# Streaming weight chunks of one k-tile through twice as many staging buffers

**Trace summary.** One profiled execution on the slowest core, in us unless ns is written; L12 is line 12 of the kernel. 1 busy time (PEld: TensorE's weight loads), 2 busy tenths in 40 slices (PEclk: granted clock), 3 DMA queues, 4 the chain that ended last, 5 costly groups with the idle time before them and its releaser, 6 DMA issues.

```text
span 820.8 us, 11545 instructions; the slowest of 8 cores (808.2 to 820.8 us)
## 1 busy us (share of the span) xinstructions
PE 652.3 (79%) x3658; PEld 322.4 (39%) x3658; DVE 478.7 (58%) x872; ACT 383.7 (47%) x735; POOL 39.1 (5%) x112
## 2 busy tenths in 40 slices
PE   0636677767999999999998734169999999999985
PEld 0312343323555545445554312025444444444431
DVE  2442875745666666666666652146756666675663
ACT  1535443323555555555555532344544554554441
POOL 0000000000000000000000000011111111111110
PEclk9966697876999999999999877579999999999997
DMA  8789436664420000000001557600100010010001
GB/s 247 190 252 279 151 102 181 203 206 155 154 104 1 1 1 1 1 1 2 1 1 52 174 165 244 210 26 1 52 27 26 35 44 26 27 51 28 26 29 74
DMA packets 42286, 72.94 MB, mean 89 GB/s; under 512 B 3276, under 2 KB 20706, under 8 KB 42227
## 3 DMA queue, kind: packets, MB, share of 16 engines
q1 hardware_dynamic: 42227, 72.21, 28.1%
HBM read 53.86 MB, written 18.35 MB: 88 GB/s over the span
## 4 chain that ended last, share of the span: by engine, by line
PE 30%; DVE 21%; DMA 18%; issue 13%; ACT 13%; POOL 2%; SPq 1%; DVEq 1%; ACTq 0%; POOLq 0%
PE ps L560 25%; DMA main<-gla_w_in 5%; DMA sts<-main 4%; DVE main L751 3%; DMA main<-cmlp_w_in 2%; ACT main L745 2%; DMA main<-st 2%; DMA main<-cmlp_w_out 2%; DVE main L1071 2%; DVE main L977 2%; ACT L647 2%; DVE main L1056 2%; DVE main L1008 2%; DMA main<-gla_w_out 2%; PE ps L540 2%
## 5 line engine op out<-in xcount | busy, mean ns | idle before, releaser
L560 PE MATMUL ps<-main 128*128 128x512 bf16 x2176 | 520.0, 396 | 36.9 <-DVE main L430 12.4
L560 PEld LDWEIGHTS ps<-main 128*128 128x128 bf16 x2176 | 213.3, 101 | 310.9 <-issue 93.4
L540 PE MATMUL ps<-main 128*128 128x128 bf16 x544 | 44.3, 228 | 57.3 <-ACT main L955 33.0
L440 ACT ACTIVATE main<-main 128x512 bf16<-128x512 f32 x56 | 37.4, 715 | 64.3 <-DMA main<-cmlp_w_in 31.1
L430 DVE TENSOR_TENSOR main<-main 128x1024 bf16<-128x1024 f32 x28 | 34.1, 1222 | 55.5 <-DMA main<-gla_w_in 28.1
L540 PEld LDWEIGHTS ps<-main 128*128 128x128 bf16 x544 | 36.2, 102 | 73.6 <-issue 66.1
L1073 ACT ACTIVATE main<-main 128x512 f32<-128x512 f32 x34 | 21.4, 630 | 75.2 <-DVE main L1071 70.4
L796 DVE SCALAR_TENSOR_TENSOR main<-main,ps 128x256 f32<-128x256 f32 x60 | 24.8, 475 | 49.5 <-PE ps L786 49.5
L647 ACT ACT_TABLE_LOAD x17 | 21.8, 1283 | 56.3 <-PE ps L560 56.3
L527 POOL TENSOR_SCALAR main<-main 128x1 f32<-128x1 f32 x51 | 9.7, 190 | 767.9 <-ACT main L952 575.7
L973 ACT ACTIVATE main<-main 128x512 f32<-128x512 f32 x34 | 25.8, 806 | 43.7 <-DVE main L969 43.7
(11 more groups left out here) (112 smaller groups left out, 751.0 us busy)
## 6 DMA issues: line engine op xcount, KB each, us to landing
main<-gla_w_in SPq DMA_DIRECT2D x24, 512.0 KB, 6.8
main<-cmlp_w_in SPq DMA_DIRECT2D x24, 512.0 KB, 4.8
main<-x SPq DMA_DIRECT2D x17, 512.0 KB, 3.4
y<-main SPq DMA_DIRECT2D x17, 512.0 KB, 2.6
main<-st SPq DMA_DIRECT2D x16, 512.0 KB, 4.4
sts<-main SPq DMA_DIRECT2D x16, 512.0 KB, 5.1
main<-gla_w_out SPq DMA_DIRECT2D x8, 512.0 KB, 6.9
main<-cmlp_w_out SPq DMA_DIRECT2D x8, 512.0 KB, 5.6
```

The source lines that it names most:

```text
L440: ins = e.activation(out=dst3[:, 2 * kp + k, c0:c0 + ncols], in_=stg[:, k, 0:ncols], func=AF.Identity, scale=scale8[:, 2 * kp + k:2 * kp + ...
L540: ins = e.transpose(out=pv[:, kt * 128:(kt + 1) * 128], in_=src[:, kt * 128:(kt + 1) * 128], identity=ident_bf[:, :])
L560: ins = e.matmul(banks[b][:, 0:ncols], lhsT=hT[:, kt, :], rhs=w3[:, kt, c0:c0 + ncols], start=(kt == 0), stop=(kt == 7))
```

**Starting point.**

| what | value |
|---|---|
| time, median of 2 runs (lowest, highest) | 820.44 us (819.61, 821.26) |
| the profiled execution's own time | 822.37 us |
| its span (slowest core, core 1); all cores | 820.8 us; 808.2 to 820.8 us |
| busy: PE, DVE, ACT, POOL | 652.3, 478.7, 383.7, 39.1 us |
| DMA moved | 72.94 MB, mean 89 GB/s |
| DMA issues of weight chunks | 24 + 8 + 24 + 8, 512 KB each |

**Reference program.**

```python
# layer 0: gated linear attention
proj = rmsnorm(x, norm_g[0]) @ gla_w_in            # 1024 x 3088: q, k, v, gate, a_low
log_a = log_sigmoid(a_low @ w_a_up + b_a_up) / 16
o, s_new = gla_chunked(q, k, v, log_a, s0)         # state of 4 heads x 128 x 256
x = x + (rmsnorm(o, g_onorm) * silu(gate)) @ gla_w_out   # 1024 x 1024
# layer 1: chunked token-mixing MLP
u, v, gate = split(rmsnorm(x, norm_g[1]) @ cmlp_w_in)    # 1024 x 3072
v = layernorm(v, ln_g, ln_b)
z = u * (tril(w_spatial) @ v + b_spatial) * silu(gate)
x = x + z @ cmlp_w_out                             # 1024 x 1024
y = rmsnorm(x, norm_final)
```

**Patch.** A chunk is one k-tile (128 rows by 512 columns, 256 KB) instead of two. The same bytes of staging memory are cut into 8 buffers instead of 4 in layer 0 and 6 instead of 3 in layer 1. Each scaling or cast covers 512 columns instead of 2 x 512 (ScalarE's scaling was two instructions of 512 columns already). The places that stepped the loader one chunk, or four chunks, now step it two, or eight.

```diff
-    wstage = [stage_blk[:, i, :] for i in range(4)]
+    wstage = [stage_blk[:, i // 2, (i % 2) * 512:(i % 2) * 512 + 512] for i in range(8)]
...
-    wstageB = [TOPC.alloc([1024], F32) for _ in range(NWB)]
+    wstageB = [TOPC.alloc([512], F32) for _ in range(2 * NWB)]
...
-    def load_weight_chunk(src_d, kp, c0, ncols, dst3, scale8, scale_res, resname, stages, sname, fence, after=()):
+    def load_weight_chunk(src_d, kt, c0, ncols, dst3, scale8, scale_res, resname, stages, sname, fence, after=()):
...
-        stg = stages[i].rearrange("p (k n) -> p k n", k=2)
-        srcv = src_d.rearrange("(k p) n -> p k n", p=128)[:, 2 * kp:2 * kp + 2, c0:c0 + ncols]
-        S.op("sp", lambda e: e.dma_start(out=stg[:, :, 0:ncols], in_=srcv),
+        stg = stages[i]
+        srcv = src_d.rearrange("(k p) n -> p k n", p=128)[:, kt, c0:c0 + ncols]
+        S.op("sp", lambda e: e.dma_start(out=stg[:, 0:ncols], in_=srcv),
              reads=fence, writes=[(sname, i)], dma="%s%d" % (sname, i))
...
-                S.op("dve", lambda e: e.tensor_tensor(out=dst, in0=stg[:, :, 0:ncols],
-                                                      in1=scale8[:, 2 * kp:2 * kp + 2].unsqueeze(2).to_broadcast([128, 2, ncols]),
+                S.op("dve", lambda e: e.tensor_tensor(out=dst, in0=stg[:, 0:ncols],
+                                                      in1=scale8[:, kt:kt + 1].to_broadcast([128, ncols]),
                                                       op=ALU.mult), reads=rd, writes=wr, after=after)
...
-                    for k in range(2):
-                        ins = e.activation(out=dst3[:, 2 * kp + k, c0:c0 + ncols], in_=stg[:, k, 0:ncols], func=AF.Identity,
-                                           scale=scale8[:, 2 * kp + k:2 * kp + k + 1])
...
+                S.op("act", lambda e: e.activation(out=dst, in_=stg[:, 0:ncols], func=AF.Identity,
+                                                   scale=scale8[:, kt:kt + 1]), reads=rd, writes=wr, after=after)
...
     def proj_chunk(hT, hT_res, w3, wname, c0, ncols, cw=256):
         loaders[wname].ensure((wname, c0 // 512 * 512))
-        for _ in range(4):
+        for _ in range(8):
             loaders[wname].step()
...
     def swap_bg():
         wst_ctr[0] = 0
         while LDB.pos < len(LDB.items):
-            if LDB.items[LDB.pos][0][1] // 512 <= swap_state["allowed"]:
-                LDB.step()
+            for _ in range(2):
+                if LDB.pos < len(LDB.items) and LDB.items[LDB.pos][0][1] // 512 <= swap_state["allowed"]:
+                    LDB.step()
             yield
```

More of the change, by code:

```diff
@@ L418, in load_weight_chunk @@
         wst_ctr[0] += 1
-        stg = stages[i].rearrange("p (k n) -> p k n", k=2)
-        srcv = src_d.rearrange("(k p) n -> p k n", p=128)[:, 2 * kp:2 * kp + 2, c0:c0 + ncols]
-        S.op("sp", lambda e: e.dma_start(out=stg[:, :, 0:ncols], in_=srcv),
+        stg = stages[i]
+        srcv = src_d.rearrange("(k p) n -> p k n", p=128)[:, kt, c0:c0 + ncols]
+        S.op("sp", lambda e: e.dma_start(out=stg[:, 0:ncols], in_=srcv),
              reads=fence, writes=[(sname, i)], dma="%s%d" % (sname, i))
-        wr = [(resname, c0 // 512 * 512, kp)]
+        wr = [(resname, c0 // 512 * 512, kt)]
         rd = [(sname, i)] + scale_res + fence
-        dst = dst3[:, 2 * kp:2 * kp + 2, c0:c0 + ncols]
+        dst = dst3[:, kt, c0:c0 + ncols]
         if n % 2 == 0:
             if scale8 is None:
-                S.op("dve", lambda e: e.tensor_copy(out=dst, in_=stg[:, :, 0:ncols]), reads=rd, writes=wr, after=after)
+                S.op("dve", lambda e: e.tensor_copy(out=dst, in_=stg[:, 0:ncols]), reads=rd, writes=wr, after=after)
             else:
-                S.op("dve", lambda e: e.tensor_tensor(out=dst, in0=stg[:, :, 0:ncols],
-                                                      in1=scale8[:, 2 * kp:2 * kp + 2].unsqueeze(2).to_broadcast([128, 2, ncols]),
+                S.op("dve", lambda e: e.tensor_tensor(out=dst, in0=stg[:, 0:ncols],
+                                                      in1=scale8[:, kt:kt + 1].to_broadcast([128, ncols]),
                                                       op=ALU.mult), reads=rd, writes=wr, after=after)
@@ L434, in load_weight_chunk @@
             if scale8 is None:
-                S.op("act", lambda e: e.activation(out=dst, in_=stg[:, :, 0:ncols], func=AF.Copy), reads=rd, writes=wr, after=after)
+                S.op("act", lambda e: e.activation(out=dst, in_=stg[:, 0:ncols], func=AF.Copy), reads=rd, writes=wr, after=after)
             else:
-                def fn(e):
-                    ins = None
-                    for k in range(2):
-                        ins = e.activation(out=dst3[:, 2 * kp + k, c0:c0 + ncols], in_=stg[:, k, 0:ncols], func=AF.Identity,
-                                           scale=scale8[:, 2 * kp + k:2 * kp + k + 1])
-                    return ins
-                S.op("act", fn, reads=rd, writes=wr, after=after)
+                S.op("act", lambda e: e.activation(out=dst, in_=stg[:, 0:ncols], func=AF.Identity,
+                                                   scale=scale8[:, kt:kt + 1]), reads=rd, writes=wr, after=after)
     def load_alow_chunk():
-        i = wst_ctr[0] % 4
+        i = wst_ctr[0] % 8
         wst_ctr[0] += 1
@@ L452, in load_alow_chunk @@
                                               in1=vecT[:, 0:8].unsqueeze(2).to_broadcast([128, 8, 16]), op=ALU.mult),
-             reads=[("wstA", i), "vecT"] + fence_l, writes=[("wA_in", 3072, kp) for kp in range(4)])
+             reads=[("wstA", i), "vecT"] + fence_l, writes=[("wA_in", 3072, kp) for kp in range(8)])
     gon8 = smalls[:, 48:56]
@@ L461, in build @@
     for cb in range(6):
-        for kp in range(4):
+        for kp in range(8):
             LD.add(("wA_in", cb * 512), lambda kp=kp, cb=cb: load_weight_chunk(
@@ L473, in wres @@
     def wres(name, c0, c1, cw=128):
-        return [(name, cb, kp) for cb in range(c0 // 512 * 512, c1, 512) for kp in range(4)]
+        return [(name, cb, kp) for cb in range(c0 // 512 * 512, c1, 512) for kp in range(8)]
     LDB = Loader()
     for cb in range(6):
-        for kp in range(4):
+        for kp in range(8):
             LDB.add(("wB_in", cb * 512), lambda kp=kp, cb=cb: load_weight_chunk(
@@ L812, in sample_bg @@
         vres = [("vbf_s", 0), ("vbf_s", 1)]
-        stage_res = [("wstA", i) for i in range(4)]
+        stage_res = [("wstA", i) for i in range(8)]
         LD.flush()
```

**Estimate beforehand.** The prediction took the ring of staging buffers and the DMA engines, not arithmetic, to bound the kernel where the change acts. Gains of 2, 5 and 1 us summed to 8 us, giving 812 us, range 803 to 821.

**After the run.** New time over old: 0.9927, so faster.

The kernel with the change took 814.4 us by the ratio of the paired runs: 0.9927 of the kernel before, with a 95% interval of 0.9903 to 0.9951, on a median before of 820.34 us. The plain median of all its runs, 815.74 us, includes three runs that a disturbed die slowed, and the comparison leaves them out.

What follows compares the result with a forecast made beforehand.

Steps and rivals of the forecast that it cites:

- 2 us in layer 0's load: Layer 0's load: six to seven rounds, 0.6 us each, make 4 us; half counted, 2 us, since DMA is near full.
- 5 us in layer 1's: Layer 1's load: about eight rounds, five after the barrier, each 0.6 to 1.2 us shorter, save 5 us.
- 1 us for last chunks that land sooner: Before each waiting projection the last chunk lands about 0.5 us sooner, twice: 1 us.
- The prediction's good side: Layer 1's load reaches layer 0's 274 GB/s over its whole 55 us, saving some 10 us.
- The refill 0.6 us sooner: Staging buffers: a half chunk is scaled in about half of 1.24 us, so its buffer is refilled some 0.6 us sooner.
- The second reason: Layer 1's load: transfers overlap better, counted within its 5 us, with no size of its own.
- Twice the issues cost nothing that the chain shows: Transfer issues in the weight loads: doubling their number adds no time visible on the chain.
- The rival built on the extra issues: Smaller transfers pay fixed time twice, the in-order issue queue lags: 0.1 us lost on each of 64 extra chunks, about 827 us.

**Why the prediction was right.**

The prediction, 812 us within 803 to 821, added up 8 us of gain: 2 us in layer 0's load, 5 us in layer 1's and 1 us for last chunks that land sooner. The kernel took 814.4 us, 6.0 us less than before. The range was wide enough to hold no gain at all. The place of the main gain and its mechanism were right; that the sum came as near as it did is in part luck, since the layer 1 term was 0.9 us too low while the two others came to about nothing.

**The main cause.** In layer 1's load the kernel before had three staging buffers of 512 KB, and its queue of transfers ran dry between chunks. When a chunk has landed, two others are queued, 1.05 MB. At the 300 GB/s that the stretch reached once it had four buffers, that is an estimated 3.5 us of work. In that time the landed chunk has to wait for its turn on a busy engine, be cast (for the input weights about 1.22 us on VectorE, 1.43 on ScalarE), and its buffer's next transfer has to be issued and start to deliver. The start is not free: in the kernel with half chunks and no more buffers no chunk landed sooner than 2.4 us after its issue, though 256 KB at 300 GB/s are 0.9 us, which leaves by estimate 1.5 us. On the slowest core the DMA share fell to 0.18 and 0.05 in single microseconds. Behind the barrier between the layers the DMA engines were busy for 0.77 of the time, at 245 GB/s (means over the cores). With six buffers of 256 KB five chunks, 1.31 MB, stay queued over a cast of about 0.7 us: 0.91 and 280 GB/s. The load behind the barrier got 2.8 us shorter, and the kernel 6 us faster (ratio 0.9927). With only layer 1's load changed the ratio was 0.9928; with a fourth buffer of 512 KB and whole chunks it was 0.9927. Both ways of keeping more queued over the hold of a buffer give the same gain within their intervals, about 2.4 us to either side. The fourth buffer shortened the load behind the barrier further, to 28.9 us from 35.2, where the change came to 32.4; that this brought no more time is not explained.

**What the finer chunk does not do.** With chunks of 256 KB but no more buffers than before, the kernel took 855.4 us (ratio 1.0406), although each chunk landed and was cast sooner. The Trainium skill's "DMA: Bandwidth & Descriptors" (Bandwidth) advises batching transfers to 1 MiB or more, from figures for transfers issued by GpSimd. Here that size did not decide: 256 KB transfers carried 280 GB/s with six buffers and 188 with three, behind the same barrier.

**The place of the gain: right for layer 1, not seen for layer 0.** The prediction counted 5 us for layer 1, from rounds shortened by 0.6 to 1.2 us, five of them behind the barrier. Layer 1 alone gave a ratio of 0.9928, or 5.9 us. Behind the barrier the profiles show 2.8 us of it, about 0.5 us for each of some five rounds and a little under the forecast's; they place the rest, less surely, ahead of the barrier (1.4 us) and behind the last weight issue (1.7 us). The prediction's good side, a load at 274 GB/s that saves 10 us, saw the rate (280 GB/s) but not the saving: it reckoned from the slowest core's 224 GB/s, where the mean of the cores was 245.

The prediction counted 2 us for layer 0, whose DMA engines were already busy 0.88 to 0.97 of the time. Layer 0 alone gave a ratio of 1.0012 (0.9990 to 1.0035): 0.8 us of gain at most. Its weights did come about 2 us sooner (last issue at 73.3 us with the change, 75.4 before), but the last store of the sample states came only 0.7 us sooner (185.3 for 186.0). Between the two the chain before goes, from 114.7 to 183 us, by the stores and loads of these states, which take over layer 0's staging memory and which the change leaves as they were:

```profile
114.74 4.97 DMA sts<-main
119.77 4.04 DMA main<-st
...
172.72 5.38 DMA sts<-main
178.16 4.39 DMA main<-st
```

From the last weight issue to the last of these stores it took 110.7 us before, 109.5 with only layer 1 changed, 112.0 with the change, 111.2 with only layer 0 changed, and 107.5 with three buffers of 512 KB in layer 0 (means over the cores). So this stretch seems to take back part of what is gained ahead of it and to make up part of a loss; why is open. Slack alone is no full answer: with those three buffers the last issue came 13 us later, the last store 9.8 us later, and the kernel was 7.8 us slower (ratio 1.0095).

**The refill 0.6 us sooner: right, but only a part.** The prediction's first reason was that a half chunk is cast in about half the time. VectorE's scaling took 688 ns where it took about 1,222. With that alone, whole transfers and each cast split over two engines, the ratio was 0.9971 (0.9949 to 0.9993), some 2.4 us. The second reason, given only in passing, was transfers that overlap better: a fourth buffer of 512 KB, with casts as long as before, gave the whole 6 us by that alone. How the change's own gain divides between the two was not measured further.

**The 1 us for an earlier last chunk did not show.** From the last weight issue to the end of the last cast it took 5.8 us before and 5.5 us with the change (means over the cores), 0.3 us of the 0.5 us counted for each projection that waits; that cast started no earlier, 4.7 and 4.9 us behind the issue. Four whole buffers, whose last chunk is as large as before, gained as much as the change.

**"Twice the issues cost nothing that the chain shows" failed.** The chain after shows a burst of eight transfer issues from 47.38 to 51.72 us in layer 0's load; before, the chain at that place held transfers with a scaling between them. What the burst costs was not measured alone. The rival built on the extra issues, 827 us, did not come: with the change the kernel took 814.4 us, and the second round behind that burst took 6.8 us, where one on the slowest core before had taken 8.1.

**What to carry to other kernels.**

For a ring of staging buffers, compare the bytes that stay queued while one landed chunk is cast and its buffer reissued, divided by the rate of a stretch that never runs dry, with the length of that hold; if they are near each other, the DMA engines can idle. Here a DMA share of 0.77 in a stretch whose chain is transfers went with it, and single microseconds at 0.05 to 0.18 showed it. Cutting the same bytes into twice as many buffers helped both sides of the comparison without more memory (ratio 0.9928 in layer 1), a further buffer helped as much (0.9927), and cutting the chunk without adding buffers made it worse (1.0406). The ring that already had a DMA share of 0.94, layer 0's, gained 0.8 us at most.

**What the runs showed that was not expected.**

The loss from too shallow a ring is steep: with half the bytes in flight in both loads the kernel took 855.4 us, about twice the loss expected. In layer 0's load, four buffers of 512 KB kept the DMA engines at 0.94 and 271 GB/s (means over the cores), three at 0.82 and 233, and four of 256 KB at 0.75 and 209.

The eight cores do not share evenly, and which are ahead changes from run to run. In the profiled execution after, core 0 drew 320 GB/s in layer 0's load and ended at 796.6 us; cores 2 and 3 drew 261 and 270 and ended at 814.4 and 818.1; in the one before, core 0 drew 241 and ended at 820.6. The mean of the cores is therefore taken here as a steadier measure of a load stage than the slowest core, and the slowest cores of two profiles are not the same core. What decides who is ahead was not looked into.
